# A bf16 conversion moved from before attention into the last projection, and the order of two splits of the first expert

### What is the reference?

```python
q, k, v, u = project(h)                       # rmsnorm(x) @ w_in
a = exp(log_sigmoid(z) + later)               # z = q k^T * scale + bias; "later" sums log_sigmoid(-z) over later keys
h = h + concat(a @ v, pool(u)) @ w_out
m = rmsnorm(h)
expert = top-2 of 8 in the top-1 of 4 groups  # 32 experts, rows sorted by expert
hid = silu(xb @ w_gate[e]) * (xb @ w_up[e])   # per block of 128 rows of one expert
h = h + gate * (hid @ w_down[e])
h = h + sigmoid(rmsnorm(h) @ w_ple_gate) * (p @ w_ple_proj)
```

### What does the change do?

The conversion of the triangle, with its wait for the load, moves from the head of VectorE's attention stage into the first piece of the last tile's output projection, behind the low part of `pT`. In the expert stage the low part of expert 0's rows is made ahead of the low parts of all four chunks of its weights, instead of between the second and the third.

```diff
                 chain(dve.memset(ones_b[:], 1.0))
-                dve.wait_ge(s_c3, 32)
-                chain(dve.tensor_copy(tri[:], tri_f[:]))
                 for what, arg in dve_plan:
...
                         if k == 1 and j == T_ALL - 1:
                             dve.wait_ge(p_hi, 1)
                             dve.tensor_tensor(out=pT_lo[:], in0=pT_raw[:], in1=pT_hi[:], op=ALU.subtract).then_inc(p_lo, 1)
+                            dve.wait_ge(s_c3, 32)
+                            chain(dve.tensor_copy(tri[:], tri_f[:]))
...
-                for j in range(2):
-                    split_lo(dve, j, 0, j, j)
                 copy_x(0, 0)
-                for j in range(2, 4):
+                for j in range(4):
                     split_lo(dve, j, 0, j, j)
                 copy_x(1, 1)
```

### What did one profiled run look like?

The page is one execution under the profiler, slowest core; times in us unless marked ns, Lnnn a source line. Parts: engine busy times, 40 slices in busy tenths (PEclk is TensorE's granted clock), DMA queues, the critical chain, the costliest instruction groups (busy, mean ns, idle before and its releaser), DMA issues. The chain is left out here.

```text
span 1389.4 us, 18490 instructions
## 1 busy us (share of the span) xinstructions
PE 1289.0 (93%) x6698; PEld 950.0 (68%) x6698; DVE 866.6 (62%) x787; ACT 779.6 (56%) x887; POOL 201.1 (14%) x207
## 2 busy tenths in 40 slices
PE   7999899959999999987999999999999999973998
PEld 3776566744655566645778787777777878852886
DVE  5435411105554576554788888888888888855554
ACT  5435311114543467534777777777877778744453
POOL 3000100000000000001122222222222222110000
PEclk9999999978999999999999999999999999996999
DMA  7766466350211111096699999999999999923552
GB/s 290 275 235 244 174 210 228 116 204 8 80 58 46 46 46 46 31 404 232 250 383 371 373 373 381 375 378 371 377 378 383 371 369 369 352 107 125 189 213 113
DMA packets 63866, 332.66 MB, mean 239 GB/s; under 512 B 12543, under 2 KB 12831, under 8 KB 49838
## 3 DMA queue, kind: packets, MB, share of 16 engines
q1 hardware_dynamic: 45374, 281.29, 51.9%
q0 software_dynamic: 18432, 50.56, 9.9%
HBM read 309.08 MB, written 39.74 MB: 251 GB/s over the span
## 5 line engine op out<-in xcount | busy, mean ns | idle before, releaser
L1331 DVE TENSOR_TENSOR w_lo<-w_gate,w_hi 128x2048 fp32r<-128x2048 f32 x64 | 146.5, 2292 | 46.6 <-ACT w_hi L1327 32.8
L1331 DVE TENSOR_TENSOR w_lo<-w_down,w_hi 128x2048 fp32r<-128x2048 f32 x64 | 146.4, 2287 | 12.3 <-ACT w_hi L1327 12.3
L1131 DVE TENSOR_TENSOR_SCAN keep<-keep 128x512 f32<-128x512 f32 (+3 forms) x96 | 88.5, 963 | 90.3 <-ACT beta L1056 90.0
L1331 DVE TENSOR_TENSOR w_lo<-w_up,w_hi 128x2048 fp32r<-128x2048 f32 x64 | 143.5, 2284 | 0.0
L398 PE MATMUL p_z<-w_in_hi,xT_hi 128*128 128x512 f32 (+1 forms) x288 | 119.1, 414 | 9.9 <-DVE w_in_lo L523 9.6
L1327 ACT ACTIVATE w_hi<-w_down 128x2048 fp32r<-128x2048 f32 x64 | 122.3, 1911 | 0.0
L1327 ACT ACTIVATE w_hi<-w_up 128x2048 fp32r<-128x2048 f32 x64 | 122.2, 1911 | 0.0
L1327 ACT ACTIVATE w_hi<-w_gate 128x2048 fp32r<-128x2048 f32 x62 | 118.5, 1912 | 0.0
L399 PE MATMUL p_z<-w_in_lo,xT_hi 128*128 128x512 f32 (+1 forms) x288 | 114.1, 396 | 0.0
L400 PE MATMUL p_z<-w_in_hi,xT_lo 128*128 128x512 f32 (+1 forms) x288 | 114.0, 396 | 0.0
L1342 PE MATMUL p_g<-w_hi,xeT_hi 128*128 128x512 f32 x256 | 104.1, 407 | 4.5 <-DVE xeT_lo L1550 4.5
(11 more groups left out here) (261 smaller groups left out, 2510.9 us busy)
## 6 DMA issues: line engine op xcount, KB each, us to landing
w_gate<-in_w_experts SPq DMA_DIRECT2D x32, 2048.0 KB, 13.0
w_up<-in_w_experts SPq DMA_DIRECT2D x32, 2048.0 KB, 16.1
w_down<-in_w_experts SPq DMA_DIRECT2D x32, 2048.0 KB, 8.3
v_sb<-in_cache_kT SPq DMA_DIRECT2D x64, 256.0 KB, 6.2
w_in_raw<-in_cache_v SPq DMA_DIRECT2D x64, 256.0 KB, 4.1
xT_raw<-in_xT_all POOLq DMA_DIRECT2D x16, 512.0 KB, 5.3
y_loaded<-expert_rows SPq DMA_DIRECT2D x8, 1024.0 KB, 6.8
x_res<-in_x_all POOLq DMA_DIRECT2D x9, 512.0 KB, 5.5
```

Source lines behind the costliest of these rows:

```text
L1131: ins = dve.tensor_tensor_scan(out=row, data0=row, data1=row, initial=first, op0=ALU.mult, op1=ALU.bypass)
L1331: dve.tensor_tensor(out=w_lo[slot][:], in0=chunk_of(c, par), in1=w_hi[slot][:], op=ALU.subtract).then_inc(lo_ready, 1)
```

### What were the times without the change?

| what | before |
|---|---|
| time, median of 3 runs | 1396.86 us |
| the profiled execution's own time | 1391.26 us |
| its span | 1389.4 us |
| mean granted TensorE clock | 0.968 of full |
| busy: PE / DVE / ACT | 93% / 62% / 56% of the span |
| attention begins on VectorE (first scan) | 314.83 us |
| experts begin on TensorE (first x_lo product) | 653.60 us |

### What happened to the run time?

The edit saved 1.3% of the run time.

The changed kernel takes 1376.79 us (median of four runs, 1374.50 to 1378.12) beside 1397.50 us of the kernel before, measured with it (four runs, 1396.52 to 1398.52): 20.7 us less by the medians, whose quotient is 0.9852. The ratio estimated from the runs is 0.9865 with a 95% interval of 0.9848 to 0.9881, which stands for 16.6 to 21.2 us less. The forecast was 1377.0 us.

The account below looks back on a forecast made before the run. Two VectorE waits were taken to bound the kernel where the change acts: for the triangle at attention's start and behind two weight splits at the experts' start. 1396.9 - 17.9 - 2.0 = 1377.0 us, range 1373.5 to 1381.0 us.

Parts of the forecast that it names:

- The next load: w_out, needed by attention's first output projection: expected to take back 0 to 1 us, or 4.7 us if landing with the triangle.
- the whole chain of attention moves with it: At attention's start TensorE and ScalarE waited for the same first scan, so all of attention would come 17.9 us earlier.
- The second part: At the experts' start, the low part of expert 0's rows starts at once, and TensorE's first product comes 2.0 us earlier.
- The gate load of expert 2: In the expert stage, issued 3.6 us later relative to the stage; needed only after expert 0's work, so no cost expected.
- the first part: At attention's start, VectorE no longer waits for the triangle, so the first scan starts 17.9 us earlier.

### Why the prediction came out right

**The main cause is the wait at the start of attention.** VectorE stood idle for 19.27 us ahead of attention's first scan until the triangle had landed, which only the routing, some 300 us later, needs. It cost the kernel that time because TensorE waited for VectorE's result. Its wait for the first attention weights (us in total, times, longest), before, then after:

```profile
PE p_at L952 <- DVE beta L1136: 18.0, 1, 18.0
```

```profile
PE p_at L952 <- DVE beta L1134: 0.3, 1, 0.3
```

The prediction took the first scan to come 17.9 us earlier. Measured from TensorE's first product of attention, it comes at 1.99 us instead of 20.22 us, 18.2 us earlier. With the conversion moved alone, the kernel took 1380.03 us beside 1397.43 us: 17.4 us of the 20.7 us. With the conversion left in its place and the triangle's load issued ahead of the other loads, it took 1380.48 us, and VectorE's wait was 1.51 us. So the wait was long because the load stood behind 4 MB of w_out and three others in the order of issue: issued last it landed after 14.1 us, issued first after 1.9 us. The Trainium skill, page "DMA: Bandwidth & Descriptors", section "Queues, rings and completion order", says that on each DMA engine the descriptors of one queue are consumed in the order of the ring. The trace agrees, with these 14.1 and 1.9 us.

**The next load stood close behind, as forecast.** The prediction put the loss to w_out at 0 to 1 us, and at 4.7 us in the worst case. TensorE waits 0.79 us for it in the changed kernel and 0.19 us with the conversion moved alone.

**The step that held only in part: that "the whole chain of attention moves with it".** The chain moves, but not unchanged. TensorE's granted clock in the first 20 us from the first scan, first before, then after, then with the conversion moved alone (two stretches each; PE busy, granted clock, DMA share, GB/s):

```profile
314.83:324.83 10.00, 8.74 (x40) 0.50 0.01 2
324.83:334.83 10.00, 10.00 (x42) 0.97 0.00 0
```

```profile
300.10:310.10 10.00, 9.73 (x46) 0.50 1.00 404
310.10:320.10 10.00, 9.21 (x33) 0.86 0.71 280
```

```profile
297.92:307.92 10.00, 9.73 (x46) 0.50 1.02 401
307.92:317.92 10.00, 9.81 (x28) 0.54 0.70 280
```

All begin at 0.50 (1.2 GHz), but the second 10 us have 0.97 before, 0.86 after and 0.54 with the conversion alone. What that costs can be read at one product, the first of the first output projection that reads the pooled rows: it starts 330.94 - 314.83 = 16.1 us behind the first scan before, 318.18 - 300.10 = 18.1 us after, and 318.32 - 297.92 = 20.4 us with the conversion alone. The waits for w_out, 0.79 and 0.19 us, are not large enough for that. From the first scan to the slot table's conversion at the end of the routing it is 630.4 - 314.83 = 315.6 us before, 617.9 - 300.10 = 317.8 us after, and 618.2 - 297.92 = 320.3 us with the conversion alone: 2.2 and 4.7 us of the gain are given back against this one profile of the kernel before. That execution, with 1391.26 us, was shorter than any other of the kernel before (1392.41 us and more), so the comparison with it may overstate the loss.

Other profiles show how far this varies. With the new order of the splits alone, which leaves attention as it was, the second 10 us have 0.81, and the way to the slot table takes 635.1 - 316.79 = 318.3 us. With the triangle's load issued first it is 0.58 and 619.56 - 299.72 = 319.8 us. With the changed kernel and ten products more ahead of the experts, whose attention is that of the changed kernel, it is 0.54 and 620.59 - 300.35 = 320.2 us. So two profiles with the late start have 315.6 and 318.3 us, and four with the early start 317.8 to 320.3 us. The Trainium skill, page "TensorE: Matmul & The Clock Gate", Part 1, says that the number of slow matmuls at a start varies from run to run of the same kernel; the trace agrees, with granted clocks of 0.97 and 0.81 for the same stage with the late start, and of 0.86 and 0.54 with the early one. How much of the loss the moved start itself causes, and why the lower clock would last longer there, stays open: six profiles whose ranges overlap don't settle it. By the times it is small: with the conversion moved alone the kernel gained 17.4 us where 17.9 us were forecast.

**The second part is small.** The prediction gave 2.0 us to making the low part of expert 0's rows first. The start is right: TensorE's wait for it fell from 4.5 to 2.5 us, and the first product comes 2.0 us earlier behind the first transpose of those rows (3.53 us instead of 5.54 us). But the time of the kernel with this part alone is 1396.71 us beside 1397.43 us, a ratio of 0.9998 (0.9983 to 1.0013), which can't be told from no change. The gate load of expert 2 was forecast to go out 3.6 us later within the stage; against the same transpose it goes out 3.5 us later (642.08 - 634.17 = 7.9 us behind it, before 651.84 - 647.47 = 4.4 us). That costs nothing that can be seen: the products for the hidden layers of experts 0 and 1 are 18.15 us apart before (670.65 and 688.80 us) and 18.17 us after (656.63 and 674.80 us).

**The sum.** 17.9 and 2.0 us were forecast; 20.7 us were measured, of which the first part alone gives 17.4 us and the second, alone, 0.7 us, with 2 us of uncertainty in each. Together these are 18.1 us, which lies within the 16.6 to 21.2 us of the whole change. That the forecast of 1377.0 us came within 0.3 us of the median is luck: the clock's loss in attention was not in the sum, and single executions of the kernel before spread over 9 us (1392.41 to 1401.30 us).

### What carries over to other kernels?

An idle time that a DMA ends, at the head of a stage, is worth a look at the order of issue: a small load issued behind megabytes lands with the megabytes, so what is needed late should be waited for late, or what is needed at once issued first. Before counting the whole wait as gain, look for the next load that the moved work meets, and for what clock TensorE has there. An idle gap ahead of TensorE's products may cost more than itself, since they can start at half clock (0.50 to 0.57 in the first 4 us of the experts' products).

### What did the runs show of the hardware that was not expected?

The lower clock at the start of the experts could be taken away by ten products whose results nobody reads: 5.5 us instead of 8.5 us for the same work, with the granted clock at 1.00 instead of 0.50 to 0.72. But the ten products put off the first product of the experts by 1.3 us, and the kernel's time, 1375.74 us beside 1376.79 us, doesn't show a gain clearly. The start of attention, ahead of all that was changed, lies between 294.6 and 298.4 us in the six profiles. Between those of the kernel before and of the changed kernel (294.6 and 298.1 us), 2.5 us come from a longer pause of TensorE in the projection (3.63 and 6.09 us idle), whose cause no profile shows, and 2.1 us from the lower clock behind it (0.83 against 0.61 at 165 to 175 us), less 1.0 us gained ahead of the pause. And the first 10 us from attention's first scan have a granted clock of 0.50 in all six profiles, also where TensorE did not stand idle for 18 us ahead of them: in the changed kernel it was busy for 7.63 of the 10 us ahead of the scan, at a granted clock of 0.95.
